# Last layer norm: the row statistics of three of five tiles on ScalarE

**Trace summary.** The page is one execution under the profiler, slowest core; times in us unless marked ns, Lnnn a source line. Parts: engine busy times, 40 slices in busy tenths (PEclk is TensorE's granted clock), DMA queues, the critical chain, the costliest instruction groups (busy, mean ns, idle before and its releaser), DMA issues.

```text
span 1527.0 us, 32726 instructions
## 1 busy us (share of the span) xinstructions
PE 1375.1 (90%) x12980; PEld 676.3 (44%) x12980; DVE 437.2 (29%) x1013; ACT 326.7 (21%) x758; POOL 316.4 (21%) x328
## 2 busy tenths in 40 slices
PE   7999899899979999997999989899998989999980
PEld 5777677674533343432334433233432333343330
DVE  2311554636753122121113211132211221211215
ACT  1102001450002222321213222131321212222220
POOL 5223200111441211112111121111221111131012
PEclk9999999669959999999999999999999999999995
DMA  9345011214247999999999999999999999999943
GB/s 298 70 83 131 1 33 51 94 56 183 95 173 307 403 406 413 407 409 408 408 411 404 411 405 410 409 407 409 405 405 411 410 407 404 406 403 410 417 183 117
DMA packets 100515, 460.85 MB, mean 302 GB/s; under 512 B 30482, under 2 KB 40862, under 8 KB 51200
## 3 DMA queue, kind: packets, MB, share of 16 engines
q1 hardware_dynamic: 81440, 426.48, 69.4%
q0 software_dynamic: 18336, 30.14, 7.8%
q10 hardware_dynamic: 592, 2.13, 0.4%
HBM read 442.21 MB, written 22.37 MB: 304 GB/s over the span
## 4 chain that ended last, share of the span: by engine, by line
PE 61%; DMA 19%; DVE 10%; SPq 6%; issue 3%; ACT 1%; ACTq 0%; POOL 0%; DVEq 0%; POOLq 0%
PE PS L1374 19%; DMA ring<-in_w_moe_dram 18%; PE PS L1396 14%; PE PS L1046 6%; PE PS L1034 6%; SPq L489 4%; PE PS L1276 4%; DVE mix L1941 2%; PE PS L1387 1%; PE PS L1356 1%; DVE qmT L1948 1%; DVE qmT L1946 1%; SPq L497 1%; PE PS L1366 1%; DVE qmT L1942 1%
## 5 line engine op out<-in xcount | busy, mean ns | idle before, releaser
L1374 PE MATMUL PS<-ring,mix 128*32 128x512 f32 x5376 | 607.3, 600 | 50.7 <-DMA ring<-in_w_moe_dram 39.1
L1374 PEld LDWEIGHTS PS<-ring,mix 128*32 128x32 f32 x5376 | 165.9, 111 | 451.7 <-issue 350.0
L769 POOL DMA_INDIRECT expert_rows<-mix,smalls x84 | 112.4, 1338 | 799.5 <-issue 509.5
L1941 DVE TENSOR_TENSOR mix<-PS,kn 128x512 f32<-128x512 f32 x84 | 58.0, 691 | 585.8 <-PE PS L1374 580.4
L962 ACT ACTIVATE mix<-PS,smalls 32x256 f32<-32x256 f32 x336 | 156.5, 466 | 184.1 <-PE PS L1396 172.6
L1396 PE MATMUL PS<-ring,mix 128*32 128x256 f32 x3328 | 188.4, 382 | 1.1 <-ACT mix L956 1.1
L1396 PEld LDWEIGHTS PS<-ring,mix 128*32 128x32 f32 x3328 | 105.1, 110 | 71.6 <-issue 3.1
L946 ACT COPY mix<-PS 128x512 f32<-128x512 f32 (+1 forms) x48 | 24.0, 535 | 463.7 <-PE PS L1366 463.7
L760 POOL DMA_INDIRECT mix<-x_rows,smalls x84 | 86.7, 1032 | 60.6 <-issue 54.0
L1034 PE MATMUL PS<-ring,xT 128*128 128x256 f32 (+1 forms) x400 | 94.2, 396 | 2.1 <-issue 1.6
L1046 PE MATMUL PS<-xT,ring 128*128 128x280 f32 x384 | 95.1, 409 | 0.0
(11 more groups left out here) (372 smaller groups left out, 1003.7 us busy)
## 6 DMA issues: line engine op xcount, KB each, us to landing
ring<-in_w_moe_dram SPq DMA_DIRECT2D x320, 1024.0 KB, 23.0
xT<-in_w_moe_dram SPq DMA_DIRECT2D x32, 1024.0 KB, 23.6
X<-in_w_moe_dram SPq DMA_DIRECT2D x32, 1024.0 KB, 27.0
ring<-in_w_in_dram SPq DMA_DIRECT2D x9, 1024.0 KB
ring<-in_w_out_dram SPq DMA_DIRECT2D x4, 1024.0 KB
X<-in_x_prompt_dram SPq DMA_DIRECT2D x4, 512.0 KB, 5.8
ring<-in_state_mlstm_C_dram POOLq DMA_DIRECT2D x1, 2048.0 KB, 16.2
ring<-in_w_in_dram SPq DMA_DIRECT2D x8, 256.0 KB
```

The lines of the kernel that those rows point to most:

```text
L769: nc.gpsimd.indirect_dma_start(out=y_dram, out_offset=bass.IndirectOffsetOnAxis(ap=lists[a][0:32, g, 1:2].bitcast(U32), axis=0), in_=ysb[g ...
L1374: ins = mm(bank(BANK0[a] + g)[32 * t:32 * t + 32, :], xgT[XBUF[a][g]][:, P * (k % 2) + 32 * (k // 2):P * (k % 2) + 32 * (k // 2) + 32], sl ...
L1941: link(V.tensor_tensor(ht, bank(BANK0[a] + g), b1b, ALU.add))
```

**Old kernel.**

- median of 3 runs: 1524.3 us (1523.84 to 1526.16)
- profiled execution, its own time: 1529.08 us
- its span: 1527.0 us
- TensorE matmul busy: 1375.1 us (90%)
- VectorE busy: 437.2 us (29%)
- ScalarE busy: 326.7 us (21%)
- GpSimd busy: 316.4 us (21%)
- mean granted TensorE clock: 0.941

**Reference program.**

```python
mu = jnp.mean(xf, -1, keepdims=True)
var = jnp.mean(jnp.square(xf - mu), -1, keepdims=True)
return ((xf - mu) * lax.rsqrt(var + LN_EPS) * g + b)
```

**Change tried.** ScalarE sums the rows of tiles 1, 3 and 4 (4 is the tile of 8 rows), turns each sum into a negative mean, and sums the squares of the differences in a second pass. VectorE takes the statistics of tiles 0 and 2 before its first norm pass, and makes both norm passes of all five tiles in order. GpSimd takes the variance from either side. Each tile has its own places for the results.

```diff
@@ -48,6 +48,7 @@
 ALPHA = 2.0 ** 0.25
 EPS = 1e-5
 TILES = (NT, 0, 1, 2, 3)
+ACT_TILES, DVE_TILES = (1, 3, 4), (0, 2)
 LIMIT, SWI = 7.0, 1.702
 NEG = -1e30
 BIG = 4096.0
@@ -439,7 +440,7 @@
         xg_in = [sem(f"xg_in{i}") for i in range(6)]
         y_out = [sem(f"y_out{i}") for i in range(4)]
         gt_mm, gt_cp, b2_mm, y_ready = (sem(n) for n in ("gt_mm", "gt_cp", "b2_mm", "y_ready"))
-        f_done, y_set, f_chain = (sem(n) for n in ("f_done", "y_set", "f_chain"))
+        f_done, y_set, f_chain, sum_done = (sem(n) for n in ("f_done", "y_set", "f_chain", "sum_done"))
         s_abc, s_scaled, gt_ready = sem("s_abc"), sem("s_scaled"), sem("gt_ready")
         steps = sem("steps")
         x_in = [sem(f"x_in{i}") for i in range(NT + 1)]
@@ -796,11 +797,13 @@
 
             for tt in range(NT + 1):
                 r = NS if small(tt) else P
-                pool.wait_ge(ln_stat, NT + tt + 2)
-                if tt >= 2:
-                    pool.wait_ge(f_done, tt - 1)
-                o = rs2[0:r, tt % 2, 0:1]
-                link(nc.gpsimd.tensor_scalar(o, bag[0:r, 2 * (tt % 2) + 1:2 * (tt % 2) + 2], 1.0, EPS, ALU.mult, ALU.add))
+                o = rs2[0:r, tt, 0:1]
+                if tt in ACT_TILES:
+                    pool.wait_ge(sum_done, ACT_TILES.index(tt) + 1)
+                    link(nc.gpsimd.tensor_scalar(o, ss2[0:r, tt, 1:2], 1.0 / D, EPS, ALU.mult, ALU.add))
+                else:
+                    pool.wait_ge(ln_stat, NT + 2 + DVE_TILES.index(tt))
+                    link(nc.gpsimd.tensor_scalar(o, ss2[0:r, tt, 1:2], 1.0, EPS, ALU.mult, ALU.add))
                 nc.gpsimd.tensor_tensor(o, o, powc[0:r, 0:1], ALU.pow).then_inc(ln_pow, 1)
 
 
@@ -1000,6 +1003,14 @@
                         if g:
                             weighted(group, 2, g - 1, q * 16 + 16 * (ROUNDS * YUSE[g - 1] + PRIME))
                     weighted(group, 2, 3, q * 16 + 16 * (ROUNDS * YUSE[3] + PRIME))
+
+            for tt in ACT_TILES:
+                r = NS if small(tt) else P
+                act.wait_ge(x_in[tt], 48 if small(tt) else 32)
+                total, low, scratch = rs2[0:r, tt, 1:2], ss2[0:r, tt, 0:1], ring[0:r, 8, 0:D]
+                link(nc.scalar.activation(scratch, zb[tt][0:r, :], ACT.Copy, accum_out=total))
+                link(nc.scalar.mul(low, total, -1.0 / D))
+                link(nc.scalar.activation(scratch, zb[tt][0:r, :], ACT.Square, bias=low, accum_out=ss2[0:r, tt, 1:2]), sum_done)
 
 
         @block.tensor
@@ -1984,24 +1995,24 @@
             dve.wait_ge(ln_in, 64)
 
             def row_statistics(tt):
+                dve.wait_ge(x_in[tt], 32)
+                for half in range(2):
+                    link(V.bn_stats(bst[:, 6 * half:6 * half + 6], zb[tt][:, 512 * half:512 * half + 512]))
+                link(V.bn_aggr(ss2[:, tt, :], bst), ln_stat)
+
+            for tt in DVE_TILES:
+                row_statistics(tt)
+            for tt in range(NT + 1):
                 r = NS if small(tt) else P
-                dve.wait_ge(x_in[tt], 48 if small(tt) else 32)
-                if tt >= 2:
-                    dve.wait_ge(ln_pow, NT + tt)
-                for half in range(2):
-                    link(V.bn_stats(bst[0:r, 6 * half:6 * half + 6], zb[tt][0:r, 512 * half:512 * half + 512]))
-                link(V.bn_aggr(bag[0:r, 2 * (tt % 2):2 * (tt % 2) + 2], bst[0:r, :]), ln_stat)
-
-            row_statistics(0)
-            for tt in range(NT + 1):
-                r, z = NS if small(tt) else P, zb[tt]
-                z = z[0:r, :]
-                if tt < NT:
-                    row_statistics(tt + 1)
-                link(V.tensor_scalar(nbias[0:r], bag[0:r, 2 * (tt % 2):2 * (tt % 2) + 1], -1.0, None, ALU.mult))
-                link(V.scalar_tensor_tensor(z, z, nbias[0:r], lng[0:r, :], ALU.add, ALU.mult))
+                z, low = zb[tt][0:r, :], ss2[0:r, tt, 0:1]
+                if tt in ACT_TILES:
+                    dve.wait_ge(sum_done, ACT_TILES.index(tt) + 1)
+                else:
+                    low = nbias[0:r]
+                    link(V.tensor_scalar(low, ss2[0:r, tt, 0:1], -1.0, None, ALU.mult))
+                link(V.scalar_tensor_tensor(z, z, low, lng[0:r, :], ALU.add, ALU.mult))
                 dve.wait_ge(ln_pow, NT + tt + 2)
-                link(V.scalar_tensor_tensor(z, z, rs2[0:r, tt % 2, 0:1], lnb[0:r, :], ALU.mult, ALU.add), f_done)
+                link(V.scalar_tensor_tensor(z, z, rs2[0:r, tt, 0:1], lnb[0:r, :], ALU.mult, ALU.add), f_done)
 
 
 def constants():
```

**Forecast.** The prediction took VectorE, working almost without pause, to bound the kernel's end: 5.13 us of statistics plus 0.57 us of negations, 5.7 us, less 0.6 us of load wait, leaves 5.1 us; forecast 1519.2 us, range 1517.0 to 1522.0.

**After the run.** The edit hardly moved the run time (-0.26%).

| | before | changed |
|---|---|---|
| median, 17 runs of each | 1523.84 us (1520.76 to 1530.99) | 1521.21 us (1517.20 to 1524.48) |
| ratio | | 0.9974 (95%: 0.9965 to 0.9984) |
| profiled execution's span | 1527.0 us | 1520.4 us |
| VectorE busy | 437.2 us | 431.9 us |
| ScalarE busy | 326.7 us | 334.3 us |

By the ratio the kernel is 0.26% faster, between 0.16% and 0.35%: 4.0 us, between 2.4 and 5.3. The two medians differ by 2.6 us (0.17%), near the low end of that interval. The two spans differ by 6.6 us, but that is not the effect. VectorE's first statistic, ahead of which the change does nothing, began at 1501.66 us before and at 1498.88 us after.

A forecast was written before the change was run, and what follows sets the result against it.

The forecast's parts named there:

- What leaves VectorE is worth 5.7 us: At the kernel's end, three statistics (5.13 us) and three negations of the mean (0.57 us) leave VectorE, together 5.7 us.
- 0.6 us for waiting on the third tile's load: VectorE wants the third tile at 1503.37 instead of 1507.89 us; 0.6 us allowed for waiting, leaving 5.1 us.
- The span ends 2.8 us after the last pass, when the last 8 rows have been stored: VectorE works almost without pause until 1524.20 us; the span ends 2.8 us later, once the last 8 rows are stored.
- ScalarE keeps up, at about 3 us a tile: ScalarE's two summing passes, 1.2 us each, make about 3 us a tile; 8 rows delivered near 1511.6 us, off the path.
- The way to no gain: ScalarE takes 5.8 us a tile, last sum near 1521 us, end stays at 1524.3 us; chance within 0.2%: 0.13.

**Why the prediction was right in direction, and where its sum was off.**

The change made the kernel 0.26% faster (0.16% to 0.35%, about 4.0 us), because VectorE, which works alone at the end, has three tiles' statistics less to take: its stretch from the first statistic to the end of the last pass fell from 22.54 to 19.28 us in the profiled pair. The prediction said 5.1 us less, 1519.2 us; the median is 1521.21 us, inside its range of 1517.0 to 1522.0. The interval of the ratio, 2.4 to 5.3 us, would still allow the 5.1; it is the traces that show two of its terms to be off: one put the gain 1.8 us too high, the other 0.6 us too low. That they partly cancel is luck.

- *What leaves VectorE is worth 5.7 us* (three statistics of 1.71 us and three negations of 0.19 us). Right: the stretch fell by 3.26 us although it gained a new wait of 2.39 us, so the work that left was worth 5.65 us.
- *0.6 us for waiting on the third tile's load.* This step failed: no row stood behind the 0.6 us, and the wait was three to four times as long. VectorE takes tile 2's statistic right after tile 0's, and waited 2.39 us for it in one trace of the changed kernel and 1.96 us in another. The tiles land in order, the third about 4 us after the first, and VectorE asks after 1.7. With ScalarE's passes reduced to 2 columns the wait was 2.42 us, so the load came at its own pace; the core's DMA engines were busy for 0.92 of the time while the first three tiles came in (1496.64 to 1502.64 us). With tile 1's statistic given back to VectorE, which does it in that pause, the stretch was 18.81 us and the time 1521.25 us, against 1520.60 us for the changed kernel on the same chip: moving the third statistic bought nothing that can be measured. The Trainium skill, "SBUF — State Buffer", section "Who interferes with whom", says that a DMA never contends with a compute engine; the run with 2 columns agrees (2.42 us of waiting, against 2.39 and 1.96).
- *The span ends 2.8 us after the last pass, when the last 8 rows have been stored.* The length was read rightly, its cause was not. SyncE had seen that store land by 1526.2 us; the end, at 1526.9 us, had waited for the drain that closes GpSimd's program, 6.27 us beyond its last power step (the raising of a tile's variance to the power -1/2). In the kernel before without that step the end came 2.2 us after the issue of the last store, in place of 2.8. The change brought GpSimd's last step forward to 1510.2 us, its drain off the path, and 0.6 us with it. The sum had neither this gain nor the 1.8 us by which the wait was longer than allowed for; 5.1 - 1.8 + 0.6 = 3.9 us, against 3.8 in the traces (25.3 to 21.5 us from the first statistic to the end), 4.0 by the ratio and 2.6 between the medians.
- *ScalarE keeps up, at about 3 us a tile.* Right: 2.66 us for its first tile (1500.20 to 1502.86 us), all sums by 1509.51 us, while VectorE wanted the last at 1515.59 us. Its passes of 1024 elements took 1.06 and 1.15 us, and reading a sum 0.19 us. What held it was the loads: it began on its first tile 10.0 us after its last work in one trace and 9.6 in another, while in the kernel before it had left the skipped loop and closed 8.5 us after its last work. The way to no gain, 5.8 us a tile, did not occur; its sum was 1 us off as well, as three such tiles from 1502.6 us end at 1520.0 and not at 1521.

GpSimd's drain is also why the better split gains nothing alone. With tiles 0 and 1 on VectorE the wait vanished and the stretch fell to 16.93 us, but the time stayed at 1521.17 us: ScalarE starts later, on tile 2, GpSimd's last step begins at 1511.40 us and takes 1.60 us instead of 0.54, and its drain then ended 2.1 us after SyncE was through. The step took longer because it began while one of VectorE's norm passes ran (below). With that last step left out as well the kernel took 1516.44 us (ratio to the kernel before 0.9952, 0.9936 to 0.9969; with the step it was 0.9978, 0.9964 to 0.9992).

**What to carry to other kernels.**

Work that moves to an earlier place asks for its data earlier: a load that the old order never waited for can bound the new one, so look up when each buffer lands before choosing which pieces to move. At the end of a program, add to each engine's last instruction the time that the engine needs to close; the chain of waits ended with the last busy instruction and showed none of it here (6.27 us for GpSimd), the closing instructions did.

**What the runs showed of the hardware that was not expected.**

- GpSimd's closing drain lasted 6.27 us beyond its last power step in all eight traces (6.8 us in all where that step took 0.54 us, 7.8 to 7.9 us where it took 1.55 to 1.60), while those of the other engines took 8 to 17 ns. The Trainium skill, "VectorE: DVE Perf Modes", section "The DRAIN you can't avoid", has the drains that the runtime puts before and after a kernel at about 12 ns on all five engines. The ones here stand on a line of the kernel itself; four were about as short, and for GpSimd's the measured 6.8 to 7.9 us decide. What GpSimd does in it, no run here shows.
- GpSimd's power step, on one value for each of 128 or 8 rows, took 0.54 to 0.57 us where no norm pass of VectorE was running when it began. That held beside a statistic too, and when a pass began 0.09 us after it. Where a pass was running, it took 1.42 to 1.60 us and ended 0.40 to 0.42 us after the end of that pass, in all eight traces.
- Tiles of 512 KB, issued 0.43 us apart, landed in order, the first 3.2 us after its issue and the fourth 7.1 us after its own (changed kernel).
